# A 32-byte buffer moved in front of the weight ring in a transformer block's kernel

### What is the reference?

```python
mod = jax.nn.silu(c) @ ada_w[l] + ada_b[l]
shift1, scale1, gate1, shift2, scale2, gate2 = [m[:, None, :] for m in jnp.split(mod, 6, axis=-1)]
h = rms_norm(x, norm1_g[l]) * (1.0 + scale1) + shift1      # 1024 x 1024
p = h @ w_in[l]                                            # 1024 x 5384
q, k, v, f_logit, p_rwkv, gate_logit = jnp.split(p, IN_SPLITS, axis=-1)
log_f = jax.nn.log_sigmoid((f_logit + fox_forget_b[l]).astype(jnp.float32))
o_fox = fox_attention(q, k, v, log_f)
o_rwkv = rwkv7_branch(token_shift(p_rwkv, shift_mu[l]), ...)
...
x = x + gate1 * (merged @ w_o[l])
...
y = hier_moe(h2, ...)        # (silu(xb @ w1[e]) * (xb @ w3[e])) @ w2[e]
```

### What does the change do?

`c_silu`, the buffer of 128 x 8 fp32 (32 bytes of each partition), is declared ahead of `w_ring` in place of behind `h_lo`. The ring, `h_hi` and `h_lo` begin 32 bytes later; `w_f` and all that is declared behind it stay where they were.

```diff
         with ExitStack() as early:
             sbe = lambda name, shape, dt=F32: early.enter_context(nc.sbuf_tensor(name, shape, dt))
+            keep["c_silu"] = sbe("c_silu", [P, KT])
             keep["ring"] = sbe("w_ring", [P, 2, KT, NC5])
             keep["h_hi"] = sbe("h_hi", [P, KT, S], F32R)
             keep["h_lo"] = sbe("h_lo", [P, KT, S], F32R)
-            keep["c_silu"] = sbe("c_silu", [P, KT])
             keep["w_f"] = sbe("w_f", [P, KT, H])
             weights = Ring(sig, keep["ring"], ins)
```

### What did one profiled run look like?

One profiled execution on the slowest core, in us unless ns is written; L12 is line 12 of the kernel. 1 busy time (PEld: TensorE's weight loads), 2 busy tenths in 40 slices (PEclk: granted clock), 3 DMA queues, 4 the chain that ended last, 5 costly groups with the idle time before them and its releaser, 6 DMA issues. The chain is left out here.

```text
span 1986.6 us, 36656 instructions
## 1 busy us (share of the span) xinstructions
PE 1772.6 (89%) x14717; PEld 1469.2 (74%) x14717; DVE 1224.0 (62%) x1634; ACT 909.9 (46%) x1312; POOL 338.1 (17%) x415
## 2 busy tenths in 40 slices
PE   1799999899969997999995989828999999999986
PEld 1588888787858885889894878716788888888862
DVE  5733245540103445777755455566899999999975
ACT  2522111122115553544432132216788888888861
POOL 2000011110011000021210001111333333333312
PEclk9899999899989997999997999958999999999997
DMA  8445466541136541010106413264899999999966
GB/s 288 147 174 201 165 216 213 203 163 42 48 78 151 120 86 52 20 51 28 33 27 236 159 48 126 95 265 165 346 387 385 385 383 387 387 380 380 382 270 252
DMA packets 116048, 393.54 MB, mean 198 GB/s; under 512 B 24736, under 2 KB 31904, under 8 KB 94416
## 3 DMA queue, kind: packets, MB, share of 16 engines
q1 hardware_dynamic: 84320, 324.01, 44.1%
q0 software_dynamic: 16848, 41.38, 5.8%
q10 hardware_dynamic: 14752, 26.29, 3.5%
HBM read 341.22 MB, written 67.18 MB: 206 GB/s over the span
## 5 line engine op out<-in xcount | busy, mean ns | idle before, releaser
L2410 DVE TENSOR_TENSOR ex_w_r<-w,ex_w_r 128x1024 fp32r<-128x1024 f32 x384 | 451.1, 1219 | 23.9 <-ACT ex_w_r L2341 10.6
L2341 ACT ACTIVATE ex_w_r<-w 128x1024 fp32r<-128x1024 f32 x384 | 403.7, 1062 | 109.6 <-PE psum L2270 86.7
L270 PE MATMUL psum<-w_hi,h_hi 128*128 128x512 f32 (+1 forms) x576 | 223.1, 387 | 9.6 <-ACT stage L477 9.5
L272 PE MATMUL psum<-w_hi,h_lo 128*128 128x512 f32 (+1 forms) x576 | 222.1, 386 | 0.0
L271 PE MATMUL psum<-w_lo,h_hi 128*128 128x512 f32 (+1 forms) x576 | 222.1, 386 | 0.0
L2268 PE MATMUL psum<-ex_w_r,ex_x_t 128*128 128x512 f32 x512 | 204.0, 398 | 4.0 <-DVE ex_x_t L2410 2.4
L2270 PE MATMUL psum<-ex_w_r,ex_x_t 128*128 128x512 f32 x512 | 201.2, 393 | 0.0
L2269 PE MATMUL psum<-ex_w_r,ex_x_t 128*128 128x512 f32 x512 | 201.1, 393 | 0.0
L477 ACT ACTIVATE stage<-psum 128x512 f32<-128x512 f32 (+1 forms) x72 | 41.4, 574 | 318.9 <-PE psum L272 198.9
L270 PEld LDWEIGHTS psum<-w_hi,h_hi 128*128 128x128 f32 x576 | 109.9, 191 | 34.3 <-issue 5.8
L271 PEld LDWEIGHTS psum<-w_lo,h_hi 128*128 128x128 f32 x576 | 109.8, 191 | 23.8 <-issue 0.2
(11 more groups left out here) (380 smaller groups left out, 3705.9 us busy)
## 6 DMA issues: line engine op xcount, KB each, us to landing
w<-in_exp_w SPq DMA_DIRECT2D x128, 1024.0 KB, 15.2
w<-in_exp_w SPq DMA_DIRECT2D x32, 2048.0 KB, 9.7
w_ring<-in_ada_w SPq DMA_DIRECT2D x12, 2048.0 KB, 10.5
w_ring<-in_w_in SPq DMA_DIRECT2D x10, 2048.0 KB, 10.5
qk<-stage_r ACTq DMA_DIRECT2D x16, 512.0 KB, 2.8
gates<-stage ACTq DMA_DIRECT2D x32, 256.0 KB, 2.3
bl_gates<-gates SPq DMA_DIRECT2D x8, 1024.0 KB, 4.7
w<-pair_rows SPq DMA_DIRECT2D x16, 512.0 KB, 10.0
```

What stands on the lines that cost most here:

```text
L270: nc.tensor.matmul(out, a_hi, b_hi, start=(i == 0), stop=False)
L272: last = nc.tensor.matmul(out, a_lo, b_hi, start=False, stop=(i == n - 1))
L2341: return nc.scalar.activation(out, src, ACT.Copy)
L2410: return nc.vector.tensor_tensor(out, whole, high.bitcast(F32), ALU.subtract)
```

### How fast was the old version?

| | |
|---|---|
| time, median of 3 runs | 1988.24 us (1987.76 to 1990.66) |
| the profiled execution's own time | 1988.36 us |
| its span | 1986.6 us |
| mean granted TensorE clock | 0.951 |
| TensorE matmul busy | 1772.6 us, 89% |
| VectorE busy | 1224.0 us, 62% |
| ScalarE busy | 909.9 us, 46% |
| projection's matmuls (L270, L271, L272; q and k chunks not counted) | 576 each, mean 386 to 387 ns |
| split of a weight chunk (L359, VectorE) | 11 times, 4229 ns; idle before it 131.1 us, for `w_hi` |

### What was expected?

TensorE's matmul pace was taken to bound the projection: 12.1 us plus 0.6 us gives 12.7 us, less about 2 us for the token shift; 1988.2 - 10.7 = 1977.5 us, expected between 1972.5 and 1986.5 us.

### Did it help?

About level: a run takes 0.43% less time than it did.

The kernel after the change took 1981.29 us (median of 6, 1979.14 to 1984.37), against 1989.91 us before (6 runs, 1987.76 to 1994.82): a ratio of 0.9957, 95% interval 0.9945 to 0.9969, 8.6 us less. The forecast was 1977.5 us. The profiled execution took 1984.37 us, the slowest of the six, with a span of 1982.6 us and a mean granted clock of 0.949. Its instructions are the same as before in kind and number on every engine.

A forecast was written before the change was run, and what follows sets the result against it.

The forecast's parts named there:

- What bounds the stretch: Projection: TensorE, busy 135.00 of 135 us, sets the stage by its matmul pace; VectorE's weight split, 131 us idle before it, sets nothing.
- The pace: Projection matmuls of 512 columns: 233.3 ns each against 227.0 in the blend, 227.1 in the experts; 6.3 ns to gain.
- The rule: Matmul operands a whole number of 128 bytes apart run fast; the projection's, 32 bytes off that, pay 6.3 ns each.
- The sum: Projection: 12.1 us from 1,920 wide matmuls plus 0.6 us from 192 narrow, less about 2 us: 10.7 us gained.
- the 2 us: Projection during the token shift, 230 to 395 us: ScalarE waits for VectorE and stores, so about 2 us of gain is lost.
- The way to the other side: Projection: the 6.3 ns belong to something else, such as row order or weight source; time stays at 1988 us; within: 0.20.

### Why was the prediction right, and the rule that it began from wrong?

**The main cause.** With the 32-byte buffer gone from between them, the two operands of the projection's matmuls begin at the same rest by 256 bytes, and a matmul of 512 columns starts every 226.7 ns where it was 233.3 ns. That was shown from both sides. With the h tiles and the ring untouched and the weight tiles moved to where they equal h by 256 bytes, the pace was 226.7 ns and the time 1979.85 us, ratio 0.9947 (0.9926 to 0.9967), against 0.9957 (0.9945 to 0.9969) for the change. With the ring and h exactly where the change puts them and the weights 32 bytes further on, it was 233.3 ns. With the ring where the change puts it and h and the weights still 32 bytes apart, it was 233.3 ns and the ratio 0.9999. These three kernels also keep `w_f` in another buffer, the one at 226.7 ns and the two at 233.3 ns alike, so that is not the cause.

**What bounds the stretch.** The prediction said that TensorE's own pace sets the projection and that VectorE's split of the weights sets nothing. It held: TensorE stayed busy for 135.00 of 135 us in mid-stage, with 635 recorded matmuls where there were 593. That count is no measure of the pace, since 80 of the 635 are narrow and 26 of the 593. The split takes a median of 4.42 us before and after.

**The pace.** The prediction took 6.3 ns as the price, from 233.3 ns in the projection against 227.0 in the blend and 227.1 in the experts. Measured: 6.7 ns.

**The rule.** The prediction took operands a whole number of 128 bytes apart as equal, and so as free of the price. This was the step that failed. With the weights moved so that the distance was 65,664 bytes, a multiple of 128 but not of 256, the matmuls took 232.4 to 233.3 ns and the kernel 1991.25 us, ratio 1.0008. The change came out fast because its distance, 65,792 bytes, is also a multiple of 256; in this step the forecast was lucky. In the two stages that I compared with, the distances (90,112 and 16,384) are too; neither the rows nor the addresses of the kernel before could tell the two rules apart, only a run at a distance like 65,664 bytes.

**The sum.** The prediction had 12.1 us for 1,920 wide matmuls, 0.6 us for the 192 of 256 columns, and 2 us lost to the token shift, which paces the end of the RWKV chunks: 10.7 us. Measured: 8.6 us between the medians, 9.1 us in the profile at the attention's start. The wide ones gave 1,920 x 6.67 ns = 12.8 us. The rest of the profile's difference lies in these terms:
- The narrow chunk with the waits behind it took 38.4 us where it took 35.3. In it the narrow matmuls did not gain 0.6 us but cost as much: 116.7 ns became 119.8. This was the term with the wrong sign. TensorE's waits for ScalarE were 13.2 us where they were 9.5. Against that, fewer steps ran at the granted half clock (11 of 213 to 214 ns where there were 21).
- In the first q chunk TensorE waited 0.7 us for VectorE's remainder of the q tile, 1.0 us with the restart of the chain. The prediction had not counted this.

12.8 - 1.0 - 3.1 (narrow chunk and its waits, net) + 0.4 (a shorter wait for `v_h`) = 9.1 us.

That a faster TensorE pays the longer waits, as the prediction said for its 2 us, is not shown. In the kernel with the ring moved and the operands 32 bytes apart, TensorE kept 233.3 ns and still waited 13.1 us, and the narrow chunk with its waits took 38.2 us. In the fast kernel with the weight tiles alone brought to equality the waits were 10.6 us. The wait in the q chunk, too, appears in two kernels at a slow pace (0.6 and 0.4 us). These stretches differ between kernels, or between executions, by about 3 us for reasons that these runs leave open. So the 2 us have no measurement of their own. From the medians, 8.6 us of the 12.8 arrived with the change and 11.5 us with the weight tiles brought to equality (1991.32 - 1979.85).

**The way to the other side.** It was that the 6.3 ns belong to something else, such as the order of rows or the source of the weights, and that the time stays. The change touched neither, and the pace came. Another cause, the ring's new place, is excluded by the kernel that gave the ring this place and left the operands 32 bytes apart: 233.3 ns.

The Trainium skill, page "TensorE: Matmul & The Clock Gate", section "Back-to-back issue gap", gives the isolated gap at full clock as N / 2.4 + 2.5 ns, an estimate of 215.8 ns for 512 columns. These traces show 226.7 ns at best and 233.3 at worst, in chains of fp32r matmuls with a weight load for each; the measurement decides. What in the chip takes the extra 6.7 ns is open.

### What carries over to other kernels?

Read the pace of a matmul chain from the distance of its starts, and compare it between stages of the same kernel: the same three lines at 233 ns in one and 227 ns in another is a find, though TensorE is busy throughout in both. Then print the allocator's addresses: a small buffer between large operand tiles can put all of them off a common rest, and here it had to be common by 256 bytes, for high and low parts alike. Do not count on all of such a gain: of 12.8 us in the wide matmuls 8.6 and 11.5 us arrived in the medians of the two fast kernels. And compare a wait over several kernels before you put its growth down to the change: here waits of 13 us stood beside the slow pace too.

### What did the runs show of the hardware?

- The distance between the SBUF addresses of a matmul's stationary and moving tiles can have a price. For fp32r matmuls of 512 columns at the full granted clock a start followed every 226.7 ns at distances that are multiples of 256 bytes (rests of 160 and 192 tried here), and every 227.0 to 227.1 ns in two other stages with such distances (rests of 160 and 128). It was 232.4 to 233.3 ns at distances 32 or 128 bytes off. If one step decides, these runs leave only 256: it must divide 65,792 and 16,384, which are fast, and not 65,664, the distance that is 128 off, which is slow. Distances 64 or 96 off were not tried, so whether one of them is free too is open.
- The price does not add up. With one of two h tiles off, the chain ran at 233.3 ns with h stationary, whether a third or two thirds of the pairs were equal. The single kinds of step did change (230.6 to 235.9 ns with only `h_lo` equal to the weights, 228.5 to 239.0 with only `h_hi` equal), and their sum stayed. Why is open.
- At 256 columns the sign turned: 119.8 and 119.9 ns in the two kernels with equal rests, 116.7 to 118.7 ns in the six others, in one profiled execution each. This I had not expected and did not follow up.
- VectorE's subtract of 4,096 columns from two SBUF tiles took 4.42 us both at equal and at unequal rests.
